# u0 and u1 with the paired matmul: both products with the weights' high part in one 416-column matmul, halves copied by ScalarE and added by GpSimd

## The chip, the cores and the metric

The kernel runs on one core of a Trainium2 chip. The metric is the device time of one execution in microseconds (us), lower is better. The core has four compute engines that matter here, each with its own queue of instructions: TensorE (PE in the rows, PEld for its weight loads), VectorE (DVE), ScalarE (ACT) and GpSimd (POOL). SyncE (SP) issues the DMAs that stream the weights. The engines meet only at semaphores.

## The reference

The reference is two transformer-like blocks over 256 tokens of width 2048 in fp32. The change touches the first block's expert layer (PEER), which picks 16 of 16,384 experts for each of 8 heads:

```python
def block(args):
    tb, ib, gb = args
    act = jax.nn.gelu(jnp.einsum('thkd,td->thk', u[ib], tb), approximate=False)
    return jnp.einsum('thk,thkd->td', gb * act, v[ib])
```

The kernel computes this densely for 208 of the tokens: for every expert `gelu(u . t)`, times a gate that is zero where the expert was not picked, times `v`. The 16,384 experts are 8 rounds of 2048. The other 48 tokens are gathered row by row and are not touched by the change.

## The kernel before

**Units.** All weights come as one stream of units, each 128 x 2048 fp32 (1 MB), through four buffers `raw`. A unit of round r is named u_r (the product with `u`) or e_r (with `v`); there are 16 units of each. The order of the stream is wq (query projection), u0, u1, e0, e1, then u2, e2, u3, e3 and so on. For each unit the weights are split in two parts of reduced precision: ScalarE writes `w_hi` (a rounded copy, line 674), VectorE writes `w_lo = raw - w_hi` (line 1117). There are two buffers of each, so the split of unit k+2 can begin only when TensorE has finished unit k. The activations are split the same way and lie in `a1_both` as [tile, half, token].

**Matmuls.** A unit is 16 tiles. For every tile three products are added into one PSUM bank: high weights by high activations, high by low, low by high. `feature_unit` (lines 1880 to 1882) issues three matmuls of 208 columns, each with its own weight load. `paired_unit` (lines 1902, 1903 and 1908) issues one of 416 columns for both products with `w_hi`, whose halves land side by side in the bank, and one of 208 columns for `w_lo`, added to the second half; the halves must be added afterwards. Rounds 2 to 7, e0 and e1 already use `paired_unit`; u0 and u1 use `feature_unit`. `paired_unit` issues the last tile's 416-column matmul at the very end, behind the optional `between(kt)` hook, and puts `mm_done` on it.

**Order of the work around u0 and u1.** Every engine's order is fixed by the program.

- VectorE in u0 finishes the top-16 search of the query keys (lines 1429 to 1451) and then makes the picks (lines 1489 to 1506), with the `w_lo` of one unit between them now and then (`fill`).
- In units 1 to 11 of u1, gates are built for 52 groups of 4 tokens, five groups to a unit. For a group VectorE makes one-hot tiles `pick_b` (line 1532) and four `pick_a` (line 1537), TensorE multiplies them (`gate_group`, line 2194) after tiles 2, 5, 8, 11 and 15 of the unit, and ScalarE moves the bank to `stage` (line 911). VectorE's order in a unit is: two groups, the `w_lo` of the next unit, three groups. Every fourth group ScalarE also sends `stage` to DRAM and copies a part into `gbuf`.
- ScalarE's order in a unit of u1 is: the first four groups' evictions, GELU of the unit from the bank (line 927; in u0 line 896), `w_hi` of unit k+2, the fifth eviction.
- GpSimd issues the 36 small DMAs that turn the picks (lines 598 to 600) and the loads of gates into `gbuf` (line 604). The gates of round 0 for tiles 8 to 15 are loaded when all of them are in DRAM. VectorE multiplies gates into act0 (`gated0`, lines 1555, 1567, 1570) in the last units of u1: one call ahead of the `w_lo` of unit 13 and one behind it, then one behind each of the next two, and into act1 during e0 (`gated1`).

Of the kernel before, what the change touches and what calls it, by code (L numbers as in the profile page):

```python
# [15 lines left out]
F32 = mybir.dt.float32  # L16
# [111 lines left out]
def build(nc, x_in, mem_in, stream, cols_in, consts_in, rows_in, wide_in, wdtf_in, keys_in,  # L128
          rel_in, onehot_in, u_rows, v_rows, out):
    ctx = ExitStack()  # L130
    with ctx:
        base = [-(-nc.sbuf_base // 32) * 32]

        def at(name, shape, dt, offset):
            return nc.alloc_sbuf_tensor_at(name, shape, dt, offset=offset)
# [79 lines left out]

        act0 = at("act0", [P, KT, T], F32, work_at)
# [72 lines left out]
        s_small = sem("s_small")  # L289
        s_dtf = sem("s_dtf")  # L290
# [245 lines left out]
        def _(pool):  # L536
# [55 lines left out]

            eng.wait_ge(idx_done, 1)
# [18 lines left out]

            for i in range(2):
                eng.wait_ge(g_write[i], 16 * ((TBLOCKS + 1 - i) // 2))
            load_gates(0, 2)
            load_gates(0, 3)
            for r in range(1, 3):
                for g in range(4):
                    eng.wait_ge(g_used, 16 * (r - 1) + 4 * (g + 1))
                    load_gates(r, g)  # L620
# [47 lines left out]
        def _(act):  # L668
# [226 lines left out]
            def gelu0(g, j):  # L895
                eng.activation(act0[:, g * 4 + j, 0:TD], bank[j][:, 0:TD], ACT.Gelu).then_inc(bank_free, 1)
            eng.wait_ge(s_xw, 16)
            feature("u0", 16, 0, gelu0, unroll=True)
# [23 lines left out]
            for k in range(16):  # L922
                u, groups = UNIT0["u1"] + k, GATES_UNIT.get(k, [])
                for q in groups[:4]:
                    evict_group(q)
                eng.wait_ge(mm_done, u + 1)
                eng.activation(act1[:, k, 0:TD], bank[k % 4][:, 0:TD], ACT.Gelu).then_inc(bank_free, 1)
                ahead(u)
                for q in groups[4:]:
                    evict_group(q)  # L930
            for name in ("e0", "e1"):
                for k in range(16):
                    ahead_first(UNIT0[name] + k)
                    ahead_rest(UNIT0[name] + k)
# [175 lines left out]
        def _(dve):  # L1110
# [446 lines left out]
            def gated0(g):  # L1557

                if g >= 2:
                    eng.wait_ge(g_full[g], 16)  # L1560
                for j in range(4):
                    weigh(act0[:, 4 * g + j, 0:TD], g, j)
# [10 lines left out]
            def gated1(k):  # L1573
# [3 lines left out]
                if k % 4 == 0:  # L1577
                    eng.wait_ge(g_full[k // 4], 16 * (1 + (k >= 8)))
                weigh(act1[:, k, 0:TD], k // 4, k % 4)
# [286 lines left out]
        def _(pe):  # L1866
# [308 lines left out]
            feature("u0", 16, a1, c0=G)  # L2175
# [21 lines left out]
            for k in range(16):  # L2197
# [10 lines left out]
                feature_unit(k, a1, between=between, c0=G)  # L2208
# [292 lines left out]
```

## Time and profile before

| what | us |
|---|---|
| median of 3 runs | 3144.41 (3139.47 to 3147.73) |
| the profiled execution | 3141.73 |
| its span | 3139.9 |
| TensorE busy, matmul | 3028.0 (96%) |
| VectorE busy | 2257.9 (72%) |
| ScalarE busy | 1426.4 (45%) |
| GpSimd busy | 180.2 (6%) |

The profile shows one execution, so durations are compared with 3141.73 us, of which the span is 3139.9. Busy time of TensorE counts overlapping matmuls and says little of how much it could still gain. The first unit of u0 ends near 552 us, the last of u1 at 791 us; these 240 us are 8% of the span, and all that the change touches.

### The profile page before, as it was taken

Reading aid. Unit: us, or ns where it says so; the run is one execution under the profiler, and the core shown is the slowest. Engines: PE = TensorE matmul, PEld = TensorE weight load, DVE = VectorE, ACT = ScalarE, POOL = GpSimd, SP = SyncE. Lnnn points to the kernel's source line nnn. Section 1 sums busy time; section 2 is a strip of 40 time slices with the busy share of each in tenths; the row PEclk is TensorE's granted clock in tenths of the full one; section 3 lists DMA queues with packets and bytes.
Section 4 is the critical chain, followed back from the end, with each engine's and each line's share of the span. In section 5 each row is a group of like instructions: output and inputs, shape, how many; then the busy total and the mean of one; then the engine's idle time right before and its main releaser. Section 6 shows DMA issues by size and latency. Waiting matters only on the chain.

```text
span 3139.9 us, 49787 instructions
## 1 busy us (share of the span) xinstructions
PE 3028.0 (96%) x19428; PEld 2811.4 (90%) x19428; DVE 2257.9 (72%) x3201; ACT 1426.4 (45%) x1762; POOL 180.2 (6%) x223
## 2 busy tenths in 40 slices
PE   7999999999998999999999999999898999999998
PEld 7899889999997999999999999998787888888887
DVE  4766559999866988888888877687655646555564
ACT  4465443366444454545454555343444333333333
POOL 1000000020000111111111100000000000000000
PEclk9999999999998999999999999999899999999999
DMA  5444454456778999999999864544343555555553
GB/s 203 174 147 139 157 200 151 169 202 234 246 254 246 361 343 355 346 349 347 349 346 351 307 265 175 189 161 148 134 164 131 187 188 187 191 188 193 190 187 134
DMA packets 101661, 705.49 MB, mean 225 GB/s; under 512 B 13320, under 2 KB 13344, under 8 KB 17728
## 3 DMA queue, kind: packets, MB, share of 16 engines
q1 hardware_dynamic: 77472, 562.07, 49.6%
q0 software_dynamic: 22192, 128.10, 11.9%
q10 hardware_dynamic: 1872, 13.63, 1.1%
q8 instruction: 80, 1.31, 0.2%
q14 instruction: 45, 0.37, 0.0%
HBM read 685.46 MB, written 18.24 MB: 224 GB/s over the span
## 4 chain that ended last, share of the span: by engine, by line
PE 83%; DVE 11%; ACT 3%; DMA 2%; issue 1%; POOL 0%; ACTq 0%; DVEq 0%; SPq 0%
PE bank L1902 27%; PE bank L1903 14%; PE bank L1930 6%; PE bank L1931 6%; PE bank L1932 6%; PE bank L1880 6%; PE bank L1882 6%; PE bank L1881 6%; DVE w_lo L1117 4%; PE bank L1908 2%; DMA set_rows<-xw_scratch 1%; DVE pick_a L1537 1%; ACT w_hi L674 1%; PE bank L1994 1%; DVE pick_b L1532 1%
## 5 line engine op out<-in xcount | busy, mean ns | idle before, releaser
L1117 DVE TENSOR_TENSOR w_lo<-raw,w_hi 128x2048 fp32r<-128x2048 f32 x532 | 1218.2, 2290 | 541.5 <-ACT w_hi L674 516.7
L1902 PE MATMUL bank<-a_both,w_hi 128*128 128x416 f32 (+1 forms) x3840 | 1227.2, 377 | 22.2 <-DVE w_lo L1117 18.1
L1903 PE MATMUL bank<-a_both,w_lo 128*128 128x208 f32 (+1 forms) x4096 | 1041.0, 264 | 0.0
L1902 PEld LDWEIGHTS bank<-a_both,w_hi 128*128 128x128 f32 x3840 | 723.4, 188 | 77.4 <-issue 21.2
L1903 PEld LDWEIGHTS bank<-a_both,w_lo 128*128 128x128 f32 x4096 | 780.4, 191 | 7.1
L674 ACT ACTIVATE w_hi<-raw 128x2048 fp32r<-128x2048 f32 x308 | 588.4, 1911 | 396.8 <-PE bank L1932 378.6
L1880 PE MATMUL bank<-a_both,w_hi 128*128 128x256 f32 (+1 forms) x1984 | 570.7, 288 | 21.2 <-DVE w_lo L1117 14.1
L687 ACT ACTIVATE w_hi<-raw 128x1536 fp32r<-128x1536 f32 x224 | 333.8, 1490 | 518.2 <-PE bank L1903 499.8
L1881 PE MATMUL bank<-a_both,w_hi 128*128 128x256 f32 (+1 forms) x1984 | 559.8, 282 | 0.0
L1882 PE MATMUL bank<-a_both,w_lo 128*128 128x256 f32 (+1 forms) x1984 | 559.5, 282 | 0.0
L1880 PEld LDWEIGHTS bank<-a_both,w_hi 128*128 128x128 f32 x1984 | 383.3, 193 | 28.4 <-issue 11.8
L1881 PEld LDWEIGHTS bank<-a_both,w_hi 128*128 128x128 f32 x1984 | 383.5, 193 | 0.3
L1882 PEld LDWEIGHTS bank<-a_both,w_lo 128*128 128x128 f32 x1984 | 383.3, 193 | 0.0
L1930 PE MATMUL bank<-w_hi,a_both 128*128 128x512 f32 x960 | 378.8, 395 | 4.3 <-DVE a_both L1790 3.4
L1932 PE MATMUL bank<-w_hi,a_both 128*128 128x512 f32 x960 | 375.9, 392 | 0.0
L1931 PE MATMUL bank<-w_lo,a_both 128*128 128x512 f32 x960 | 375.8, 391 | 0.0
L1930 PEld LDWEIGHTS bank<-w_hi,a_both 128*128 128x128 f32 x960 | 181.7, 189 | 43.6 <-issue 5.0
L1932 PEld LDWEIGHTS bank<-w_hi,a_both 128*128 128x128 f32 x960 | 181.5, 189 | 38.4
L1931 PEld LDWEIGHTS bank<-w_lo,a_both 128*128 128x128 f32 x960 | 181.6, 189 | 37.1
L1902 PE MATMUL bank<-e_both,w_hi 128*128 128x416 f32 x480 | 146.0, 367 | 0.0
L693 ACT ACTIVATE w_hi<-raw 128x512 fp32r<-128x512 f32 x224 | 138.3, 617 | 0.0
L1903 PE MATMUL bank<-e_both,w_lo 128*128 128x208 f32 x512 | 127.1, 258 | 0.0
(327 smaller groups left out, 2534.7 us busy)
## 6 DMA issues: line engine op xcount, KB each, us to landing
raw<-stream_dram SPq DMA_DIRECT2D x532, 1024.0 KB, 4.8
gates_scratch<-stage ACTq DMA_DIRECT2D x13, 1024.0 KB, 4.4
gbuf<-gates_scratch POOLq DMA_DIRECT2D x30, 416.0 KB, 7.0
x<-x_dram SPq DMA_DIRECT2D x2, 1024.0 KB, 6.8
x_scratch<-x POOLq DMA_DIRECT2D x1, 2048.0 KB, 11.4
set_rows<-xw_scratch POOLq DMA_DIRECT2D x2, 1024.0 KB, 22.2
mem<-mem_dram POOLq DMA_DIRECT2D x1, 2048.0 KB, 10.0
xm<-x_scratch POOLq DMA_DIRECT2D x1, 2048.0 KB, 12.6
```

The source lines that it names most:

```text
L674: eng.activation(w_hi[k % SPLIT][:, :], raw[:, k % RAW, :], ACT.Copy).then_inc(hi_done, 1)
L687: eng.activation(w_hi[k % SPLIT][:, 0:PART], raw[:, k % RAW, 0:PART], ACT.Copy)
L693: eng.activation(w_hi[k % SPLIT][:, PART:UNIT], raw[:, k % RAW, PART:UNIT], ACT.Copy).then_inc(hi_done, 1)
L1117: eng.tensor_tensor(w_lo[k % SPLIT][:, :], raw[:, k % RAW, :], w_hi[k % SPLIT][:, :].bitcast(F32), ALU.subtract).then_inc(split_done, 1)
L1880: mm(o, hi[:, ks], tile(0, kt), start=kt == 0, stop=False)
L1881: mm(o, hi[:, ks], tile(1, kt), start=False, stop=False)
L1882: last = mm(o, lo[:, ks], tile(0, kt), start=False, stop=kt == KT - 1)
L1902: mm(o, hi[:, ks], pair, start=kt == 0, stop=False)
L1903: inst = mm(o2, lo[:, ks], pair[:, 0, :], start=False, stop=False, skip_group_check=True)
L1930: mm(o, tile(0, k0 + k)[:, ts], hi[:, ns], start=first and k == 0, stop=False)
L1931: mm(o, tile(0, k0 + k)[:, ts], lo[:, ns], start=False, stop=False)
L1932: last = mm(o, tile(1, k0 + k)[:, ts], hi[:, ns], start=False, stop=end and k == 3)
```

## The change

u0 and u1 use `paired_unit` on `a1_both`. ScalarE no longer applies GELU to the bank: `copy_half` copies all 416 columns of the bank into one of two buffers `halves`, waits for its own copy and then frees the bank. GpSimd's `add_half` adds the two halves into act0 or act1, and ScalarE's `gelu_half` applies GELU in place one unit later. GpSimd's queue now has the adds of the first 18 units ahead of the 36 small DMAs, those of units 18 to 28 ahead of the two loads of gates, and those of 29 to 31 ahead of the following loads. VectorE waits for `gelu_done` before it multiplies gates in.

```diff
+            def add_half(n):
+                eng.wait_ge(half_copied, n + 1)
+                two = halves[:, n % 2, :]
+                eng.tensor_tensor((act0, act1)[n // 16][:, n % 16, 0:TD], two[:, 0:TD], two[:, TD:2 * TD], ALU.add)\
+                    .then_inc(half_added, 1)
+            for n in range(18):
+                add_half(n)
             eng.wait_ge(idx_done, 1)
...
+            for n in range(18, 16 + LAST_GROUP + 2):
+                add_half(n)
             for i in range(2):
                 eng.wait_ge(g_write[i], 16 * ((TBLOCKS + 1 - i) // 2))
             load_gates(0, 2)
             load_gates(0, 3)
+            for n in range(16 + LAST_GROUP + 2, 32):
+                add_half(n)
...
-            def gelu0(g, j):
-                eng.activation(act0[:, g * 4 + j, 0:TD], bank[j][:, 0:TD], ACT.Gelu).then_inc(bank_free, 1)
+            def copy_half(n):
+                eng.wait_ge(mm_done, UNIT0["u0"] + n + 1)
+                if n >= 2:
+                    eng.wait_ge(half_added, n - 1)
+                eng.activation(halves[:, n % 2, 0:2 * TD], bank[n % 4][:, 0:2 * TD], ACT.Copy).then_inc(half_copied, 1)
+                eng.wait_ge(half_copied, n + 1)
+                eng.sem_inc(bank_free, 1)
+            def gelu_half(n):
+                eng.wait_ge(half_added, n + 1)
+                dst = (act0, act1)[n // 16][:, n % 16, 0:TD]
+                eng.activation(dst, dst, ACT.Gelu).then_inc(gelu_done, 1)
             eng.wait_ge(s_xw, 16)
-            feature("u0", 16, 0, gelu0, unroll=True)
+            for n in range(16):
+                copy_half(n)
+                ahead(UNIT0["u0"] + n)
+                if n >= 1:
+                    gelu_half(n - 1)
...
-                eng.wait_ge(mm_done, u + 1)
-                eng.activation(act1[:, k, 0:TD], bank[k % 4][:, 0:TD], ACT.Gelu).then_inc(bank_free, 1)
+                copy_half(16 + k)
                 ahead(u)
+                gelu_half(15 + k)
...
-            feature("u0", 16, a1, c0=G)
+            feature("u0", 16, a1_both, unit=paired_unit, c0=G)
...
-                feature_unit(k, a1, between=between, c0=G)
+                paired_unit(k, a1_both, between=between, c0=G)
```

On TensorE, in u1, the end of a unit with gate groups. Before (`w_hi_51` and `w_hi_50` are the two buffers, so the change of name is the start of the next unit; `mm_done` is on the last L1882):

```order
L1882 MATMUL bank<-a_both,w_lo_53 128x208
L1880 MATMUL bank<-a_both,w_hi_51 128x208
L1881 MATMUL bank<-a_both,w_hi_51 128x208
L1882 MATMUL bank<-a_both,w_lo_53 128x208
L2194 MATMUL bank<-pick_a,pick_b 128x128 [waits oha_done,g_evict,ohb_done]
L2194 MATMUL bank<-pick_a,pick_b 128x128 [waits oha_done] x3
L1880 MATMUL bank<-a_both,w_hi_50 128x208 [waits bank_free,split_done]
L1881 MATMUL bank<-a_both,w_hi_50 128x208
```

The same place with the change, where `mm_done` is on L1945:

```order
L1939 MATMUL bank<-a_both,w_hi_51 128x416
L1940 MATMUL bank<-a_both,w_lo_53 128x208 x2
L2231 MATMUL bank<-pick_a,pick_b 128x128 [waits oha_done,g_evict,ohb_done]
L2231 MATMUL bank<-pick_a,pick_b 128x128 [waits oha_done] x3
L1945 MATMUL bank<-a_both,w_hi_51 128x416
L1939 MATMUL bank<-a_both,w_hi_50 128x416 [waits bank_free,split_done]
L1940 MATMUL bank<-a_both,w_lo_52 128x208
```

The unit's last matmul now stands behind the fifth gate group; before, it stood ahead of it.

On GpSimd, around the two loads of round 0's gates (`gbuf<-gates_scratch`). Before:

```order
L599 DMA row_gate<-picked 16x16
L600 DMA row_rs<-stat 16x1
L604 DMA gbuf<-gates_scratch 128x13x64 [waits g_write1,g_write0]
L604 DMA gbuf<-gates_scratch 128x13x64
L604 DMA gbuf<-gates_scratch 128x13x64 [waits g_used] x8
```

With the change:

```order
L612 DMA row_gate<-picked 16x16
L613 DMA row_rs<-stat 16x1
L601 TENSOR_TENSOR act_124<-halves 128x208 [waits half_copied] x11
L617 DMA gbuf<-gates_scratch 128x13x64 [waits g_write1,g_write0]
L617 DMA gbuf<-gates_scratch 128x13x64
L601 TENSOR_TENSOR act_124<-halves 128x208 [waits half_copied] x3
L617 DMA gbuf<-gates_scratch 128x13x64 [waits g_used] x8
```

The loads now stand behind the add of unit 28, which is unit 12 of u1, and the later ones behind that of its unit 15.

## Rows read from the trace of the kernel before

**Rows 1.** The page: shares of the chain that ended last, by engine.
```profile
PE 83%; DVE 11%; ACT 3%; DMA 2%; issue 1%; POOL 0%; ACTq 0%; DVEq 0%; SPq 0%
```
**Rows 2.** Timeline of ScalarE, end of u1 (start, duration, what, idle before).
```profile
785.65 0.34 ACT L927 ACTIVATE act<-bank 128x208 f32<-128x208 f32 x1 [3.21 <-PE bank L1882]
...
785.89 1.91 ACT L674 ACTIVATE w_hi<-raw 128x2048 fp32r<-128x2048 f32 x1
...
791.01 0.34 ACT L927 ACTIVATE act<-bank 128x208 f32<-128x208 f32 x1 [3.21 <-PE bank L1882]
```
**Rows 3.** Groups by line, 1050 to 1100 us, units of paired matmuls.
```profile
L1903 PE MATMUL bank<-a_both,w_lo 128*128 128x208 f32 x168 | 41.7, 258 | 0.0
```
**Rows 4.** Timeline of VectorE in u0: the w_lo that waited for w_hi.
```profile
584.80 2.29 DVE L1117 TENSOR_TENSOR w_lo<-raw,w_hi 128x2048 fp32r<-128x2048 f32 x1 [0.62 <-ACT w_hi L674]
...
590.16 2.29 DVE L1117 TENSOR_TENSOR w_lo<-raw,w_hi 128x2048 fp32r<-128x2048 f32 x1 [1.48 <-ACT w_hi L674]
...
595.52 2.29 DVE L1117 TENSOR_TENSOR w_lo<-raw,w_hi 128x2048 fp32r<-128x2048 f32 x1 [1.99 <-ACT w_hi L674]
...
647.95 2.29 DVE L1117 TENSOR_TENSOR w_lo<-raw,w_hi 128x2048 fp32r<-128x2048 f32 x1 [3.43 <-ACT w_hi L674]
```
**Rows 5.** Groups by line and shape, ScalarE: plain copies out of a bank.
```profile
L765 ACT ACTIVATE fox_t<-bank 128x384 f32<-128x384 f32 x16 | 7.8, 487 | 0.3
...
L1030 ACT ACTIVATE v<-bank 128x512 f32<-128x512 f32 x4 | 2.2, 596 | 7.9 <-PE bank L1932 7.9
```
**Rows 6.** Timeline of VectorE inside u1: two successive w_lo.
```profile
698.49 2.29 DVE L1117 TENSOR_TENSOR w_lo<-raw,w_hi 128x2048 fp32r<-128x2048 f32 x1
...
708.86 2.29 DVE L1117 TENSOR_TENSOR w_lo<-raw,w_hi 128x2048 fp32r<-128x2048 f32 x1
```
**Rows 7.** Timeline, same unit: TensorE's last product and fifth group, ScalarE behind them.
```profile
705.91 0.27 PE L1882 MATMUL bank<-a_both,w_lo 128*128 128x208 f32 x1
...
706.02 1.07 PE L2194 MATMUL bank<-pick_a,pick_b 128*128 128x128 f32 x8
...
706.84 0.34 PE L1880 MATMUL bank<-a_both,w_hi 128*128 128x208 f32 x1
...
706.68 0.34 ACT L927 ACTIVATE act<-bank 128x208 f32<-128x208 f32 x1
...
706.92 1.91 ACT L674 ACTIVATE w_hi<-raw 128x2048 fp32r<-128x2048 f32 x1
```
**Rows 8.** Windows: busy us (instructions) by engine, TensorE's clock, DMA share, GB/s.
```profile
572.00:578.00 6.00, 4.37 (x31) 4.20 (x31) 5.93 (x22) 2.14 (x2) 0.00 (x0) 0.85 0.23 68
...
660.00:670.00 10.00, 9.60 (x86) 9.63 (x86) 10.00 (x26) 6.86 (x8) 10.00 (x21) 1.00 0.59 212
...
700.00:710.00 10.00, 9.73 (x87) 9.59 (x87) 10.00 (x27) 7.42 (x9) 0.00 (x0) 1.00 0.80 303
...
760.00:770.00 10.00, 8.28 (x60) 8.14 (x59) 5.15 (x10) 3.81 (x7) 0.00 (x0) 0.83 0.55 210
```
**Rows 9.** Timeline of TensorE: matmuls behind three of its waits.
```profile
575.28 0.36 PE L1880 MATMUL bank<-a_both,w_hi 128*128 128x208 f32 x1 [1.63 <-DVE w_lo L1117]
...
660.40 1.17 PE L2194 MATMUL bank<-pick_a,pick_b 128*128 128x128 f32 x8 [1.40 <-DVE pick_a L1537]
...
763.44 1.59 PE L2194 MATMUL bank<-pick_a,pick_b 128*128 128x128 f32 x8 [1.72 <-DVE pick_a L1537]
```
**Rows 10.** Timeline of GpSimd and VectorE behind the last gate group.
```profile
770.29 3.56 POOL L604 DMA_DIRECT2D gbuf<-gates_scratch  x3 [100.05 <-DMA gates_scratch<-stage]
...
779.54 1.22 DVE L1555 TENSOR_TENSOR act<-act,gbuf 128x208 f32<-128x208 f32 x4
```
**Rows 11.** The page, DMA issues: the loads of gates, us to landing last.
```profile
gbuf<-gates_scratch POOLq DMA_DIRECT2D x30, 416.0 KB, 7.0
```
**Rows 12.** Groups by line, GpSimd: the nearest to an add of 208 columns.
```profile
L569 POOL MEMSET qk_pad<- 64x1024 f32 x4 | 3.8, 948 | 19.0 <-PE bank L2011 18.8
...
L550 POOL TENSOR_TENSOR stat<-stat 128x2 f32<-128x2 f32 x3 | 2.2, 723 | 0.2
```

More of the change, by code:

```diff
@@ L214, in build @@
         cross_t = at("cross_t", [P, 2, 512], F32, work_at + 20480)
+        halves = at("halves", [P, 2, 512], F32, tmp_at)
         act0 = at("act0", [P, KT, T], F32, work_at)
@@ L289, in build @@
         s_small = sem("s_small")
+        half_copied = sem("half_copied")
+        half_added = sem("half_added")
+        gelu_done = sem("gelu_done")
         s_dtf = sem("s_dtf")
@@ L925, in _ @@
                     evict_group(q)
-                eng.wait_ge(mm_done, u + 1)
-                eng.activation(act1[:, k, 0:TD], bank[k % 4][:, 0:TD], ACT.Gelu).then_inc(bank_free, 1)
+                copy_half(16 + k)
                 ahead(u)
+                gelu_half(15 + k)
                 for q in groups[4:]:
                     evict_group(q)
+            gelu_half(31)
             for name in ("e0", "e1"):
@@ L1560, in gated0 @@
                     eng.wait_ge(g_full[g], 16)
+                eng.wait_ge(gelu_done, 4 * g + 4)
                 for j in range(4):
@@ L1578, in gated1 @@
                     eng.wait_ge(g_full[k // 4], 16 * (1 + (k >= 8)))
+                eng.wait_ge(gelu_done, 16 + k + 1)
                 weigh(act1[:, k, 0:TD], k // 4, k % 4)
```

## The prediction

> **What bounds the kernel now.** I read the chain of waits first, then the timelines of the 240 us that the change touches. The chain runs through TensorE for 83% and VectorE for 11% [rows 1], which is true of the whole and not of u0 and u1. Where TensorE is alone the bound, at the end of u1, ScalarE's GELUs stand 791.01 - 785.65 = 5.36 us apart and sit idle 3.21 us for TensorE between them [rows 2]: that is a unit of 48 matmuls of 208 columns, 0.112 us each. A unit of paired matmuls costs less: 168 of its second matmuls in 50 us is 0.298 us a tile, 4.76 us a unit [rows 3]. So a unit saves 0.60 us of TensorE, and 32 units 19 us, if nothing else sets their pace.
>
> Something else does. In u0 only four of the `w_lo` subtractions waited for ScalarE, 0.62, 1.48, 1.99 and 3.43 us [rows 4]; between them VectorE worked on the top-16 search and the picks without a pause, and TensorE waited for it. In u1 two successive `w_lo` stand 708.86 - 698.49 = 10.37 us apart without idle time before either [rows 6], and VectorE is busy 10.00 of 10 us [rows 8]. Units 1 to 11 of u1, a third of the work touched, go at VectorE's pace. Only the last four units of u1 and some of u0 go at TensorE's.
>
> **u0.** The removed weight loads give 0.60 us a unit. ScalarE's path from the end of a unit to `w_hi` grows: now GELU holds it back by 785.89 - 785.65 = 0.24 us [rows 2]; a copy of 416 columns lies between 487 ns for 384 and 596 ns for 512 [rows 5], some 0.52 us, and the wait for its own end adds perhaps 0.09 us. So 0.61 in place of 0.24, 0.37 us later. The four waiting `w_lo` gain so: the first 0.60 - 0.37 = 0.23 us, the second 1.20 - 0.37 = 0.83, the third 1.80 - 0.37 = 1.43 (each has one more faster unit behind it, and these stay under the waits of 0.62, 1.48 and 1.99). From there VectorE is the bound again and carries the 1.43 along; the fourth can give 0.5 more, if TensorE's clock holds. The term is -1.4 us, at best -2, at worst 0.
>
> **Units 1 to 10 of u1.** VectorE's work does not change, so TensorE's saving buys nothing here. But the event that lets ScalarE begin `w_hi` moves. Before, it is the end of the last product, 705.91 + 0.27 = 706.18, and the fifth gate group is issued behind it, at 706.02 [rows 7]. Now the last 416-column matmul stands behind that group. The group holds TensorE for 706.84 - 706.02 = 0.82 us; the seven tiles between VectorE's `w_lo` and it are 7 x 0.037 = 0.26 us faster (0.335 less 0.298 a tile). The last matmul begins where the next unit's first began, less that, 706.84 - 0.26 = 706.58, and lasts 0.34 us for 208 columns and some 0.1 more for 416. That puts the end at 707.0. The copy, the own wait and the handoff bring `w_hi` to start at 707.0 + 0.06 + 0.61 = 707.7, and after 1.91 us [rows 7] it is done at 709.6. VectorE wants it at 708.86 [rows 6]: today it is done at 708.83, and this unit's `w_hi` began as late as 706.92 only because the copy into `gbuf` stood ahead of the GELU at 706.68; in the other units there is about 0.4 us to spare. So each unit's `w_lo` comes up to 0.75 us late, and VectorE has no idle time to take it from. What is queued behind it is everything: the next three groups on VectorE, TensorE's third group, the next `w_hi`. The delay feeds no further (the next unit meets the same sum), so it is a constant per unit. I take 0.6 us, since the handoffs and the 0.1 in it are guesses; bounds 0.2 and 0.9. This falls on the `w_lo` issued in units 2 to 10: 9 x 0.6 = +5.4 us. In unit 11 TensorE already waits 1.72 us behind the same chain [rows 9]; there the whole 0.82 + 0.37 counts, less 0.4 us for the unit's faster tiles: +0.7.
>
> **The end of u1.** GpSimd loads the gates of tiles 8 to 15 from 770.29 on [rows 10]; they land 7.0 us after issue [rows 11], before VectorE wants them at 779.54. Now the add of unit 12 stands ahead. That unit ends near 774.9 - 0.5 on the same scale; with the copy (0.6) and the add (0.6) the first load is issued near 775.6, 5.3 us later, and lands near 782.6. VectorE stands 3 us at its gate multiplication, and behind it is the `w_lo` of unit 15, done near 788 in place of 785, where TensorE wants it at 785.6. The unit runs 0.6 us faster, so e0 would begin 1.9 us late; but the `w_lo` of e0's first unit stands behind the next gate multiplication as well and is late by about 2.5, and a fall of the clock behind a stall of this size can add 1.6. I take +3.0, bounds 0 (loads land in 5) and +6 (they land with the stream in the way). Four more loads now start at e0 and land just about when `gated1` first wants them; VectorE has 0.5 us a unit to spare there: 0 to 1, counted in the bounds.
>
> **The adds on GpSimd.** No row shows an add of 208 columns. Nearest are a memset of 1024 columns at 948 ns and arithmetic on two at 723 [rows 12]; I take 0.6 us, with 0.2 and 1.5 as ends. Two buffers and a GELU one unit behind hide that: a unit lasts 5 us or more. ScalarE's 32 GELUs come behind `w_hi`, where it has idle time. What the adds may do to VectorE is not in the trace: no elementwise instruction of GpSimd reads memory beside VectorE for long. Bounds: 0 and the whole add in each of some 26 units at VectorE's pace, 16 us. I take +1, near the bottom, because in u1 the add falls right ahead of the new stall, which absorbs it.
>
> The Trainium skill, "SBUF — State Buffer", section "Who interferes with whom", says that a VectorE instruction with two SBUF inputs and a GpSimd instruction that reads SBUF exclude each other for the whole instruction. By it each add could hold up a `w_lo` or a `pick_b` by the add's length, once a unit, which is the upper end above; that is a rival below. No row of before can confirm it.
>
> **Sum.** -1.4 + 5.4 + 0.7 + 3.0 + 1.0 = +8.7 us on the profiled execution's 3141.73. Its span is 3139.9 and the rest, 1.8 us, does not change. The profiled execution lies 2.7 us under the median of the runs, so I add the sum to the median: 3144.4 + 8.7 = 3153.
>
> **The rivals.**
>
> - *Faster: VectorE's pace does not rule.* If `w_hi` of the gate units still arrives before VectorE asks for it, and the loads of gates land in time, the two positive terms go. What is left is u0's 1.4 to 2 us and four units at the end with up to 0.4 each (5.36 down to 4.95, the chain copy 0.61, `w_hi` 1.91, `w_lo` 2.29 and handoffs of 0.15): -4 us, 3140. The full 19 us, 3125, would need TensorE to be the bound everywhere; rows 6 and 8 speak against it. It decides at 0.4 us of spare time per unit, against an added 1.2. For it speaks only that the handoffs are guesses. A little of its chance goes to a gain past 9.4 us that I cannot place.
> - *The clock falls in the gate units.* TensorE needs 16 x 0.298 + 5 x 0.9 = 9.3 us of a unit that now lasts 11.0, so it waits 1.7 us in each, about 1.4 of them for its third group, which stands behind the `w_lo`. A wait of 1.63 us in u0 was followed by a stretch of granted clock 0.85, and one of 1.72 us by 0.83 [rows 8, 9]; a wait of 1.40 us at 660.40 left the clock at 1.00. If the lower level is granted for some 3.3 us of a unit, half of that, 1.6 us, goes straight into the late `w_hi`: 9 x 1.6 = 15, total +24, 3168. The wait is at the edge of what the rows show.
> - *The adds block VectorE.* If an add costs VectorE its whole length in the units of u0 and in part of u1, +8 to +10 more: +17, 3162. It needs the adds to meet two-input work; in u0 much of VectorE's work has one input.
> - *The gate units lose little (0.2 us each) and the loads cost one or two.* Then all cancels: +2, 3146.
>
> **How the numbers follow.** The forecast has 0.55, from 3147 to 3160 by its own bounds; the clock 0.15; the adds 0.10; the small loss 0.08; faster 0.12. What a measurement of this kernel can tell from no change is 0.3%, or 9.4 us: 3135 to 3153.8. Above it lie the clock, the adds and four tenths of the forecast: 0.15 + 0.10 + 0.22 = 0.47. Below it lies half of the faster case, 0.06, which runs from 3125 to 3140. Within it lie the rest of the forecast, the small loss and the other half: 0.33 + 0.08 + 0.06 = 0.47. The range of 8 in 10 leaves out most of the faster case and the worst of the clock: 3141 to 3170.
>
> **What would show it.** In the profile after: units of paired matmuls at 4.76 to 5.0 us at the end of u1; `w_lo` in the gate units about 11.0 us apart, each with an idle time before it that ScalarE's `w_hi` ends; `w_hi` starting 0.6 us behind a copy that starts behind the fifth group; VectorE idle some 3 us at a gate multiplication released by a DMA; the granted clock in 660 to 760 us (1.00 for the forecast, 0.85 to 0.95 for the second rival). Wrong it is if `w_lo` stays 10.4 us apart, or if VectorE's own instructions get longer than 2.29 and 0.69 us.

## The result: 13 us slower, and where the profile shows it

| | before | changed |
|---|---|---|
| median, us | 3144.53 (3139.31 to 3151.17, 12 runs) | 3157.64 (3154.51 to 3166.35, 12 runs) |
| the profiled execution, us | 3141.73, span 3139.9 | 3154.51, span 3152.7 |

The ratio is 1.0043, with an interval of 1.0034 to 1.0053: 13.1 us slower. That is more than the 0.3% that a measurement of this kernel can tell from no change, and it is inside the forecast's range (3141 to 3170), 4.6 us above the forecast of 3153.

The page of the changed kernel: the engines' busy time, the chain's shares, and the loads of gates.

```profile
PE 3011.8 (96%) x18916; PEld 2791.3 (89%) x18916; DVE 2265.6 (72%) x3201; ACT 1442.8 (46%) x1794; POOL 214.1 (7%) x255
...
PE 81%; DVE 11%; ACT 3%; DMA 2%; issue 2%; POOL 0%; ACTq 0%; DVEq 0%; SPq 0%; POOLq 0%
...
gbuf<-gates_scratch POOLq DMA_DIRECT2D x30, 416.0 KB, 8.1
```

TensorE's share of the chain falls from 83% [rows 1] to 81%: its work became shorter and the program did not. The loads land after 8.1 us in place of 7.0 [rows 11].

The pace is best read from the `w_lo` subtractions, since every unit has one. Here is by how much later than in the profile of before they start, at the borders of the stages (offsets at the two ends of a stage, and what the stage adds; all of one profiled execution each):

| stage, by the `w_lo` of before | before, start | changed, start | added |
|---|---|---|---|
| u0, first | 550.15 | 548.05 | |
| u0 to here | 657.11 | 656.15 | +1.1 |
| gate units, nine intervals | 750.25 | 756.04 | +6.7 |
| unit 11 | 760.14 | 767.08 | +1.2 |
| the end of u1, into e0 | 796.64 | 806.21 | +2.6 |
| steady to here | 960.62 | 970.09 | -0.1 |

That is 11.6 us over the stretch that the change touches. The profiled execution had entered u0 2.1 us earlier than that of before, and lost about 3 us more in three places behind the stretch. The part on what is open takes these up.

**The gate units.** VectorE's timeline over one unit (start, duration, what, in brackets the idle time before it and what ended it):

```profile
700.85 2.29 DVE L1152 TENSOR_TENSOR w_lo<-raw,w_hi 128x2048 fp32r<-128x2048 f32 x1 [0.31 <-ACT w_hi L691]
703.06 0.69 DVE L1567 TENSOR_TENSOR pick_b<-consts,pickT 128x512 f32<-128x512 f32 x1
703.66 1.11 DVE L1572 TENSOR_SCALAR pick_a<-consts,pickT 128x128 f32<-128x128 f32 x4
...
709.57 0.69 DVE L1567 TENSOR_TENSOR pick_b<-consts,pickT 128x512 f32<-128x512 f32 x1
710.17 1.43 DVE L1572 TENSOR_SCALAR pick_a<-consts,pickT 128x128 f32<-128x128 f32 x4
711.88 2.29 DVE L1152 TENSOR_TENSOR w_lo<-raw,w_hi 128x2048 fp32r<-128x2048 f32 x1 [0.28 <-ACT w_hi L691]
```

Two `w_lo` stand 711.88 - 700.85 = 11.03 us apart, against 10.37 [rows 6]. There are two losses in it. The second `w_lo` waits 0.28 us for `w_hi`, where before it waited for nothing. And the four `pick_a` ahead of it take 1.43 us, where the other four sets of the unit take 1.11. Together 0.28 + 0.32 = 0.60; the remaining 0.07 is that the `w_lo` no longer starts into the tail of the `pick_a`. Where VectorE does not wait, an instruction starts some 0.08 us ahead of the end of the one before it: 703.06 + 0.69 - 703.66 = 0.09 in the rows above.

The same unit on TensorE, ScalarE and GpSimd:

```profile
707.95 1.07 PE L2231 MATMUL bank<-pick_a,pick_b 128*128 128x128 f32 x8
708.77 0.44 PE L1945 MATMUL bank<-a_both,w_hi 128*128 128x416 f32 x1
...
709.25 0.52 ACT L917 ACTIVATE halves<-bank 128x416 f32<-128x416 f32 x1 [0.31 <-PE bank L1945]
709.94 1.91 ACT L691 ACTIVATE w_hi<-raw 128x2048 fp32r<-128x2048 f32 x1 [0.17 <-ACT halves L917]
...
709.84 0.90 POOL L601 TENSOR_TENSOR act<-halves 128x208 f32<-128x208 f32 x1 [10.15 <-ACT halves L917]
```

The last matmul of the unit (line 1945) stands behind the fifth gate group (line 2231), ends at 709.21, the copy starts at 709.25 and takes 0.52 us, and `w_hi` starts 0.17 us behind its end, because ScalarE waits there for its own copy. `w_hi` ends at 711.85 and VectorE starts at 711.88. GpSimd's add begins at 709.84, beside the last `pick_b` and `pick_a` of the unit.

**The end of u1.** GpSimd and VectorE:

```profile
780.05 1.47 POOL L601 TENSOR_TENSOR act<-halves 128x208 f32<-128x208 f32 x1 [4.22 <-ACT halves L917]
781.47 2.58 POOL L617 DMA_DIRECT2D gbuf<-gates_scratch  x2
...
788.80 1.33 DVE L1590 TENSOR_TENSOR act<-act,gbuf 128x208 f32<-128x208 f32 x4 [2.01 <-DMA gbuf<-gates_scratch]
...
792.03 2.28 DVE L1152 TENSOR_TENSOR w_lo<-raw,w_hi 128x2048 fp32r<-128x2048 f32 x1
```

The loads are issued at 781.47 in place of 770.29 [rows 10]; 6.7 us of this is what the kernel had lost by then (its `w_lo` at 778.75 is the one at 772.02 before). VectorE stands 2.01 us at its gate multiplication. The add ahead of the loads took 1.47 us beside a `w_lo`; an add with nothing of that kind beside it takes 0.63.

**The clock.** Windows of the changed kernel (length, busy time of PE, PEld, DVE, ACT and POOL with instructions, granted clock, DMA share, GB/s):

```profile
660.00:670.00 10.00, 9.00 (x70) 8.70 (x68) 9.72 (x24) 7.74 (x9) 4.86 (x10) 1.00 0.52 207
700.00:710.00 10.00, 8.52 (x65) 8.25 (x64) 9.69 (x25) 7.24 (x11) 0.16 (x1) 1.00 0.66 249
...
780.00:785.00 5.00, 3.91 (x18) 3.81 (x19) 4.96 (x14) 2.18 (x2) 3.99 (x3) 0.75 0.51 169
```

TensorE is busy 8.52 of 10 us where it was 9.73 [rows 8]. In each of these units it waits 1.48 or 1.49 us for its third gate group, and the clock stays at 1.00. At the end of u1 it falls, to 0.75 in the five microseconds from 780 on; before, it fell to 0.83 from 760 to 770 [rows 8].

### The profile page after: what moved, and what is told of

Same layout as the page of the kernel before. It is cut to its first block, busy times and chain, and to the rows that moved or that the text cites. A ratio compares the mean times of both kernels' runs of the same rounds, so it can differ in the third digit from the quotient of the medians.

```text
span 3152.7 us, 48895 instructions
## 1 busy us (share of the span) xinstructions
PE 3011.8 (96%) x18916; PEld 2791.3 (89%) x18916; DVE 2265.6 (72%) x3201; ACT 1442.8 (46%) x1794; POOL 214.1 (7%) x255
## 3 DMA queue, kind: packets, MB, share of 16 engines
q8 instruction: 77, 1.26, 0.2%
## 4 chain that ended last, share of the span: by engine, by line
PE 81%; DVE 11%; ACT 3%; DMA 2%; issue 2%; POOL 0%; ACTq 0%; DVEq 0%; SPq 0%; POOLq 0%
PE bank L1939 27%; PE bank L1940 14%; PE bank L1967 6%; PE bank L1968 6%; PE bank L1969 6%; PE bank L1917 5%; PE bank L1919 5%; PE bank L1918 5%; DVE w_lo L1152 4%; PE bank L1945 2%; ACT w_hi L691 2%; DMA set_rows<-xw_scratch 1%; PE bank L2231 1%; PE bank L2031 1%; DVE tmp L1336 1%
## 5 line engine op out<-in xcount | busy, mean ns | idle before, releaser
L1939 PE MATMUL bank<-a_both,w_hi 128*128 128x416 f32 (+1 forms) x4320 | 1387.2, 379 | 43.3 <-DVE w_lo L1152 39.2
L1940 PE MATMUL bank<-a_both,w_lo 128*128 128x208 f32 (+1 forms) x4608 | 1171.2, 264 | 0.0
L1939 PEld LDWEIGHTS bank<-a_both,w_hi 128*128 128x128 f32 x4320 | 817.1, 189 | 103.4 <-issue 39.0
L1917 PE MATMUL bank<-a_both,w_hi 128*128 128x256 f32 x1472 | 423.8, 288 | 13.6 <-DVE w_lo L1152 7.5
L1918 PE MATMUL bank<-a_both,w_hi 128*128 128x256 f32 x1472 | 417.2, 283 | 0.0
L1919 PE MATMUL bank<-a_both,w_lo 128*128 128x256 f32 x1472 | 417.0, 283 | 0.0
L1917 PEld LDWEIGHTS bank<-a_both,w_hi 128*128 128x128 f32 x1472 | 283.0, 192 | 19.3 <-DVE w_lo L1152 8.5
L1918 PEld LDWEIGHTS bank<-a_both,w_hi 128*128 128x128 f32 x1472 | 283.3, 192 | 0.3
```

Source lines behind the costliest of these rows:

```text
L1917: mm(o, hi[:, ks], tile(0, kt), start=kt == 0, stop=False)
L1918: mm(o, hi[:, ks], tile(1, kt), start=False, stop=False)
L1919: last = mm(o, lo[:, ks], tile(0, kt), start=False, stop=kt == KT - 1)
L1939: mm(o, hi[:, ks], pair, start=kt == 0, stop=False)
L1940: inst = mm(o2, lo[:, ks], pair[:, 0, :], start=False, stop=False, skip_group_check=True)
```

## Experiments

Nine kernels, each timed beside the kernel before. "Unit" below is the distance of two `w_lo` in the gate units: 10.35 us in the kernel before and 11.04 us in the changed one. "The stretch" is the part up to 960 us, read from the trace as in the table above. The quotient of two medians can differ by up to 0.1% from the ratio given.

| run | median, us | before beside it | ratio and interval |
|---|---|---|---|
| e1_late | 3148.45 | 3142.72 | 1.0017 (1.0006 to 1.0028) |
| e2_adds | 3148.30 | 3142.72 | 1.0018 (1.0007 to 1.0028) |
| e3_early | 3154.25 | 3142.72 | 1.0027 (1.0018 to 1.0037) |
| e4_writeonly | 3156.37 | 3142.72 | 1.0040 (1.0029 to 1.0052) |
| e5_loads | 3160.50 | 3143.12 | 1.0045 (1.0032 to 1.0058) |
| e6_defer | 3154.38 | 3143.12 | 1.0038 (1.0023 to 1.0053) |
| e7_all | 3152.15 | 3143.12 | 1.0019 (1.0008 to 1.0029) |
| e8_last4 | 3146.12 | 3143.12 | 1.0006 (0.9995 to 1.0017) |
| e9_ceiling | 3144.78 | 3143.52 | 1.0000 (0.9991 to 1.0009) |

### One suspected cost at a time, put into the kernel before

**e1_late: only the order at the end of a unit.**

```diff
                     mm(o, hi[:, ks], tile(1, kt), start=False, stop=False)
+                    if between and kt == KT - 1:
+                        between(kt)
                     last = mm(o, lo[:, ks], tile(0, kt), start=False, stop=kt == KT - 1)
```

> The kernel before with one edit: in u1's gate units the last of the 48 matmuls, which carries mm_done, is issued behind the fifth gate group in place of ahead of it. Nothing else of the change. Theory (late mm_done): w_hi ready 0.8 us later per unit, of which about 0.4 us was spare, so w_lo in the gate units 10.7 to 10.9 us apart in place of 10.35, each behind an idle time ended by w_hi; +4 to +5 us over the gate units and +0.8 in unit 11: total 3149 to 3150. Rival (GpSimd's adds alone lengthen the gate units): 10.35 us apart, no idle time, total 3144.

Measured: 5.7 us on the medians, 4.6 over the stretch of the trace. Two `w_lo`, one unit apart:

```profile
708.93 2.29 DVE L1117 TENSOR_TENSOR w_lo<-raw,w_hi 128x2048 fp32r<-128x2048 f32 x1 [0.36 <-ACT w_hi L674]
...
719.73 2.29 DVE L1117 TENSOR_TENSOR w_lo<-raw,w_hi 128x2048 fp32r<-128x2048 f32 x1 [0.36 <-ACT w_hi L674]
```

They stand 10.80 us apart, 0.45 more than before, and each waits 0.36 us for `w_hi`. The nine intervals lose 4.1 us. Nothing else of the change is in this kernel, so the place of the last matmul makes this stall by itself. Unit 11 loses 0.9.

**e2_adds: only adds on GpSimd**, reading constants and writing to memory that nobody reads.

```diff
+            def dummy_add(n):
+                eng.wait_ge(bank_free, 4 * ROUND0["u0"] + 4 + n + 1)
+                own.do(eng.tensor_tensor(halves[:, n % 2, 0:TD], consts[:, 0:TD], consts[:, TD:2 * TD], ALU.add))
```

> The kernel before with one addition: GpSimd adds two 208-column pieces of the constants into a scratch buffer when each of the 29 units u0 0 to u1 12 has been read out; the matmuls, ScalarE and the data stay as before. Theory (a GpSimd instruction that reads memory holds up VectorE's): in the gate units one group of four pick_a of 1.4 us in place of 1.1 per unit, w_lo 10.65 to 10.7 us apart with no idle time, +3.5 us there; in u0 2 to 2.5 us, since some of VectorE's work there has two inputs; total +5 to +6, 3150. Rival (the late mm_done is the whole loss): 10.35 us apart and 3144 to 3145.

Measured: 5.6 us on the medians, 5.4 over the stretch: 1.9 in u0, 3.9 in the gate units, and 0.4 given back at the end. Of the 1.9, four multiplications by `onehot` make 1.3; the rest came with a granted clock of 0.66 from 630 to 635. VectorE and GpSimd in one of the gate units:

```profile
719.97 0.68 DVE L1541 TENSOR_TENSOR pick_b<-consts,pickT 128x512 f32<-128x512 f32 x1
720.58 1.56 DVE L1546 TENSOR_SCALAR pick_a<-consts,pickT 128x128 f32<-128x128 f32 x4
...
721.09 0.71 POOL L596 TENSOR_TENSOR halves<-consts 128x208 f32<-128x208 f32 x1 [8.98 <-ACT act L936]
```

The four `pick_a` take 1.56 us where the add runs beside them, against 1.11: 0.45 us lost in a unit of 10.80, with no idle time before the `w_lo`. An add of 0.7 us costs VectorE something over half of its length, and where VectorE sets the pace the program loses that.

### One suspected cost at a time, taken out of the changed kernel

**e3_early: the last matmul ahead of the fifth group again.**

```diff
-                    if between:
+                    if between and not last:
                         between(kt)
                 mm(o, hi[:, ks], pair, start=False, stop=True).then_inc(mm_done, 1)
+                if between:
+                    between(KT - 1)
```

> The changed kernel with one edit: the paired unit's last 416-column matmul, with mm_done, is issued ahead of the fifth gate group. Theory (two terms): VectorE's idle time of 0.28 us before each w_lo goes, the 0.31 us of longer pick_a stays: w_lo 10.7 us apart in place of 11.04, -3 us over the gate units and about -1 in unit 11; total 3153 to 3154. If the late mm_done were the only cause: 10.35 us apart, -6 to -7, 3151. If it were no cause: 11.04 and 3157.6.

Measured: the wait for `w_hi` is gone and most units take 10.66 to 10.68 us. 0.3 us of the 0.69 stays, the add beside the `pick_a`. The gate units lose 3.3 us in place of 6.7. Of this only a part is seen in the whole stretch (8.9 us), since the profiled execution lost 1.5 us in u0 under a granted clock of 0.67 from 640 to 645.

**e4_writeonly: the add becomes a write without reads.** The halves are not added: the output is not the reference's.

```diff
-                eng.tensor_tensor((act0, act1)[n // 16][:, n % 16, 0:TD], two[:, 0:TD], two[:, TD:2 * TD], ALU.add)\
-                    .then_inc(half_added, 1)
+                eng.memset((act0, act1)[n // 16][:, n % 16, 0:TD], 0.5).then_inc(half_added, 1)
```

> The changed kernel with GpSimd's add replaced by a memset of the same 208 columns: the two halves are not added (the activations of the dense tokens are a constant), GpSimd writes but reads nothing. Theory (GpSimd's reads hold up VectorE, and the late w_hi is hidden in part behind that): pick_a groups all 1.11 us, so VectorE asks for w_hi 0.3 to 0.4 us sooner and waits for it 0.6 us in place of 0.28; w_lo stays about 11.0 us apart in the gate units; u0 gains 2 to 2.5 us against the changed kernel. Total 3155. Rival (the two losses simply add): 10.65 us apart, -3.5 us more, 3151 to 3152. If writes hold up VectorE as reads do: nothing changes, 3157.6.

```profile
708.37 0.68 DVE L1566 TENSOR_TENSOR pick_b<-consts,pickT 128x512 f32<-128x512 f32 x1
708.97 1.11 DVE L1571 TENSOR_SCALAR pick_a<-consts,pickT 128x128 f32<-128x128 f32 x4
710.69 2.29 DVE L1151 TENSOR_TENSOR w_lo<-raw,w_hi 128x2048 fp32r<-128x2048 f32 x1 [0.61 <-ACT w_hi L690]
...
708.63 0.27 POOL L601 MEMSET act<- 128x208 f32 x1 [10.77 <-ACT halves L916]
...
651.10 0.69 DVE L1557 COPY pickT<-bank 128x512 f32<-128x512 f32 x1 [1.15 <-PE bank L2219]
...
650.00:652.00 2.00, 2.00 (x10) 1.97 (x10) 0.90 (x2) 1.97 (x3) 0.00 (x0) 0.50 1.04 438
```

The sets of `pick_a` take 1.11 us again (one 1.14), and the wait for `w_hi` grows to 0.61 us. The unit stays at 11.04. So the two losses lie on top of one another: the add takes 0.3 us out of the time in which VectorE would have waited anyway. That is why e4 gives back nothing in these units, though it removes one of the two losses. This kernel is also the cleanest measure of the stall alone: 6.3 us in the gate units, 1.15 in unit 11, 2.4 at the end, and 0.0 in u0, 9.8 together. With the adds it is the 11.6 of the changed kernel, 1.8 more: 1.1 in u0, 0.4 to 0.5 once in the gate units, 0.2 at the end.

The 0.0 and the 1.1 in u0 need a correction. By the `w_lo` at 645.69 this execution had gained 0.6 us on before, where the changed kernel had lost 1.15: 1.7 us between them.
**e5_loads: the loads of gates one add earlier.**

```diff
-            for n in range(18, 16 + LAST_GROUP + 2):
+            for n in range(18, 16 + LAST_GROUP + 1):
                 add_half(n)
```

> The changed kernel with one edit: on GpSimd the add of unit 28 (u1's unit 12) stands behind the two loads of round 0's gates, not ahead of them. Theory (the queue order costs the tail 2 to 2.6 us): VectorE's wait of 2.01 us for the load of gates goes, the w_lo of u1's unit 15 stands 5.3 to 5.8 us behind that of unit 14 in place of 7.5, and e0 begins 2 us sooner than in the changed kernel; 3155.5. Rival (the loads are late whatever stands ahead, because of the stream): the wait stays above 1 us and the total does not move, 3157.6.

Measured: the wait at the gate multiplication is gone, and from the third `w_lo` of the end of u1 into e0 the kernel adds 0.6 us where the changed one adds 2.4. But the total is no better, 1.0045 against 1.0043, and 3160.5 us where 3155.5 was expected. The conversions of this kernel, and one of its gate units:

```profile
779.99 1.54 DVE L1603 CAST e_both<-act 128x208 fp32r<-128x208 f32 x4 [1.91 <-DMA gates_scratch<-stage]
...
784.91 1.66 DVE L1590 TENSOR_TENSOR act<-act,gbuf 128x208 f32<-128x208 f32 x4
...
685.00:690.00 5.00, 5.00 (x30) 4.96 (x29) 4.41 (x14) 1.68 (x3) 0.75 (x2) 0.69 0.97 338
```

The four conversions take 1.54 us in place of the 0.80 of other sets, beside GpSimd's issue of the loads, and the granted clock was 0.85 and 0.81 in the ten microseconds ahead of 780. Up to the first `w_lo` of the end of u1 that costs 1.1 us more than in the changed kernel, so that the whole end of u1 adds 2.0 in place of 2.6: of the 1.8 us gained, 0.6 is left. And in one gate unit the granted clock was 0.69 for 5 us; the interval with it was 1.4 us longer than the same interval of the changed kernel. This is the second rival's event. It occurred once in this execution and in none of the gate units of the changed kernel's.

**e6_defer: ScalarE's wait for its own copy behind `w_hi`.**

```diff
                 ahead(u)
+                free_half(16 + k)
                 gelu_half(15 + k)
```

(`free_half` is the wait and the count of `bank_free`, taken out of `copy_half`; the same in u0.)

> The changed kernel with one edit: ScalarE waits for its own copy and frees the bank behind the w_hi of the unit, not ahead of it. Theory (ScalarE's path of copy, own wait and w_hi counts in full while VectorE waits for w_hi): w_hi starts 0.25 us sooner behind the copy's start, VectorE's 0.28 us of idle time before w_lo falls to nearly 0, w_lo 10.75 to 10.8 us apart in the gate units, -2.5 us over them and under 1 us in unit 11 and behind: total 3154.5. Rival (the group ahead of mm_done is all there is to it, ScalarE's share is hidden): 11.04 apart, 3157.6.

Measured: no wait before most `w_lo`, 10.75 us a unit, and 4.3 us lost in the gate units in place of 6.7. The whole stretch adds 10.6 us in place of 11.6, since this execution lost 1.3 in u0 under a granted clock of 0.66 (640 to 645) and 0.9 more than the changed kernel at the end of u1, where the clock was 0.66 from 770 to 775. The ratio, 1.0038, cannot be told from the changed kernel's 1.0043; the gain is seen in the gate units of the trace alone.

### All of them, and the bound

**e7_all: e3, e5, e6, and the later loads spread between the adds.** The edit is the sum of these three diffs, with one add ahead of each of the four loads that follow.

> The changed kernel with three edits together: the last matmul ahead of the fifth gate group, ScalarE's own wait behind w_hi, and the loads of gates on GpSimd ahead of the adds of units 28 to 31, one add ahead of each later load. Theory (what is left is only the adds' reads against VectorE): 0.33 to 0.37 us a gate unit, 3.3 in all, none in unit 11, 1 to 2 in u0, the tail as before or 0.4 better: 3148 to 3149, still slower than before. Rival (the gain of the paired matmul comes through once its order is mended): 3143 or less.

Measured: 10.67 us in most units, nothing lost in unit 11, 1.1 at the end; 6.3 us over the stretch, of which 1.2 fell in u0 under a lower clock. The ratio is 1.0019: more than half of the loss is mended, and the kernel is still slower than before. The median, 3152.15, lies 3 us above the expectation; this execution lost 5.4 us behind the stretch (see what is open).

**e8_last4: the paired matmul only in the last four units of u1**, which the prediction took for TensorE's [rows 2]; the rest as before. The copy's own wait stands behind `w_hi` here, and the first two loads of gates ahead of the adds.

```diff
-                feature_unit(k, a1, between=between, c0=G)
+                if k < 12:
+                    feature_unit(k, a1, between=between, c0=G)
+                else:
+                    paired_unit(k, a1_both, between=between, c0=G)
```

> The kernel before with the paired matmul, the copy, the add and the late GELU in units 12 to 15 of u1 alone, the loads of gates first in GpSimd's queue. These are the only units in a row that go at TensorE's pace before. Theory (VectorE needs 5.32 us for each of the first three of them, so that TensorE's 0.5 us a unit is not bought): e0 begins 0 to 0.7 us sooner, total 3142 to 3144, the same as before. Rival (the saving is real there): 2 us and more sooner.

Measured: no gain, and over the end of u1 a loss of about 1 us, where a gain of 0 to 0.7 was expected: two `w_lo` there stand 5.64 us apart where 5.32 was the distance before. Beside the adds VectorE's conversions and products become longer (0.96 us for four conversions in this kernel, 0.80 without an add beside them).

```profile
789.74 0.96 DVE L1594 CAST e_both<-act 128x208 fp32r<-128x208 f32 x4
```

A later pair stands 5.93 us apart. The kernel before shows why nothing could be gained here:

```profile
777.34 2.29 DVE L1117 TENSOR_TENSOR w_lo<-raw,w_hi 128x2048 fp32r<-128x2048 f32 x1
...
782.66 2.28 DVE L1117 TENSOR_TENSOR w_lo<-raw,w_hi 128x2048 fp32r<-128x2048 f32 x1
```

VectorE has no idle time before either of them, and they stand 5.32 us apart, against TensorE's 5.36. The unit had 0.04 us to give on VectorE, and the adds took more.

**e9_ceiling: e7 with the write in place of the add.** The halves are not added.

> The changed kernel with the three mends of order (last matmul ahead of the fifth gate group, ScalarE's own wait behind w_hi, loads of gates first) and with GpSimd's add replaced by a memset of the same columns, so that the halves are not added and GpSimd reads nothing. It shows what the paired matmul could bring in u0 and u1 if the adds cost VectorE nothing. Theory (VectorE sets the pace, TensorE's 19 us are not bought): w_lo in the gate units 10.35 us apart as before, u0 0.6 to 1.5 us shorter, the tail within 0.5 us of before; e0 begins 1 to 2 us sooner, total 3141 to 3144, the same as before. Rival (the reads were what hid a real gain): 3138 or less.

```profile
707.14 2.29 DVE L1156 TENSOR_TENSOR w_lo<-raw,w_hi 128x2048 fp32r<-128x2048 f32 x1
...
717.49 2.29 DVE L1156 TENSOR_TENSOR w_lo<-raw,w_hi 128x2048 fp32r<-128x2048 f32 x1
```

10.35 us a unit, as before, with nothing waited for. u0 is 1.3 us faster, everything else within 0.1: -1.3 us over the stretch, and a ratio of 1.0000 (0.9991 to 1.0009). This kernel has every saving of TensorE and nearly none of the costs that were found, and it gains nothing that can be measured; its execution lost 3.0 us behind the stretch, which is taken up under what is open. Against e7, which differs in the add alone, the trace shows 7.6 us less; 1.2 of it is e7's fall of the clock in u0, so 6.4 goes to the add against the shorter write. So once the stalls are mended the adds are most of what is left, and TensorE's 19 us are not there to be had, since VectorE sets the pace.

## Why the prediction was right or wrong, step by step

| step | forecast | changed kernel | a write in place of the add (e4) |
|---|---|---|---|
| u0 | -1.4 | +1.1 | 0.0 |
| gate units | +5.4 | +6.7 | +6.3 |
| unit 11 | +0.7 | +1.2 | +1.15 |
| end of u1 | +3.0 | +2.6 | +2.4 |
| adds | +1.0 | in the rows above | 1.8 is the difference, 2.4 without e4's fall of the clock |
| sum | +8.7 | +11.6 | +9.8 |

**What bounds u0 and u1: right for units 1 to 11, wrong for the end of u1.** That VectorE's pace rules units 1 to 11 was read from two rows [rows 6, 8]; e9 shows it, where TensorE's whole saving changes nothing. The last four units were taken for TensorE's alone, from ScalarE's rows [rows 2]. VectorE needs 5.32 of their 5.36 us, and e9, whose adds are gone, gains nothing there. The sum put no gain there, so the slip moved only the rival that the kernel becomes faster, which counted up to 0.4 us for each of the four.

**The stall of the gate units: right in its mechanism.** The forecast had 0.6 us a unit from the last matmul behind the fifth group, the longer copy and the own wait. In e4, where nothing covers it, the wait is 0.60 to 0.66 us; e1 shows the first of the parts alone (0.36), e3 takes that part out and the wait is gone, e6 takes out the own wait and it is gone from most units. The copy took 0.52 us as read between two shapes [rows 5]; the own wait 0.17 where 0.09 was taken. The term came out 1.3 us too small (6.7 for 5.4): by e4's 6.3, 0.9 of it is the stall itself, most of that the 0.07 to 0.1 us of overlap that goes with every wait and was not in the term; 0.4 is the adds' share.

**Unit 11: right in kind, too small.** The parts named give 0.82 + 0.37 - 0.4 = 0.8, put down as 0.7; 1.15 was lost, as `w_lo` waited 2.23 us in place of 1.10. The 0.4 us that the faster tiles were to give back does not show; no run takes it apart.

**u0: wrong, the term that missed.** The forecast let the gain grow by 0.60 us with each waiting `w_lo` to 1.43 at the third ("each has one more faster unit behind it"). The changed kernel:

```profile
583.06 2.29 DVE L1152 TENSOR_TENSOR w_lo<-raw,w_hi 128x2048 fp32r<-128x2048 f32 x1 [0.52 <-ACT w_hi L691]
...
587.90 2.29 DVE L1152 TENSOR_TENSOR w_lo<-raw,w_hi 128x2048 fp32r<-128x2048 f32 x1 [0.96 <-ACT w_hi L691]
...
593.35 2.29 DVE L1152 TENSOR_TENSOR w_lo<-raw,w_hi 128x2048 fp32r<-128x2048 f32 x1 [2.07 <-ACT w_hi L691]
...
585.19 0.52 ACT L917 ACTIVATE halves<-bank 128x416 f32<-128x416 f32 x1 [1.97 <-PE bank L1945]
...
585.49 0.45 PE L1939 MATMUL bank<-a_both,w_hi 128*128 128x416 f32 x1 [0.33 <-DVE w_lo L1152]
...
597.88 2.61 DVE L1537 TENSOR_TENSOR onehot<-onehot,top_f 128x2048 f32<-128x2048 f32 x1
```

The distances of the three `w_lo` are 4.84 and 5.45 us, against 5.36 and 5.36 [rows 4]. The first faster unit gives 0.52, the second gives nothing: TensorE itself now waits 0.33 us for a `w_lo` (585.49). The chain from a copy over `w_hi` to the end of `w_lo` is 590.19 - 585.19 = 5.00 us, which is longer than the 4.84 of a unit. The forecast had this chain for the end of u1 (4.95, in the first rival) and did not set it against the paired unit in u0. So 0.5 us is gained where 1.4 was forecast. In the changed kernel the adds take more than the gain: 0.45 us at the first one, and 0.32 on each of four multiplications by `onehot` (2.61 in the row, 2.29 before). e4, which has no adds, had gained 0.6 before its clock fell; e9, with the own wait moved as well, reaches -1.3.

**The adds: the size was too low.** The forecast took +1, and gave as the reason that in u1 the new stall absorbs the add. That part held: against e4's the stall of 0.61 is 0.28 in the changed kernel, as the `pick_a` grow. What was put too low is u0, where no stall absorbs anything: 1.7 of the 2.4 us (0.45 and four times 0.32). One more place was missed. GpSimd issues 36 small DMAs for the picks at 0.5 us each, and with an add ahead of them these now run on to 683; the next add waits behind them and falls into the middle of a unit.

```profile
681.04 1.47 DVE L1572 TENSOR_SCALAR pick_a<-consts,pickT 128x128 f32<-128x128 f32 x4
682.43 0.68 DVE L1567 TENSOR_TENSOR pick_b<-consts,pickT 128x512 f32<-128x512 f32 x1
683.03 1.44 DVE L1572 TENSOR_SCALAR pick_a<-consts,pickT 128x128 f32<-128x128 f32 x4
...
688.26 1.43 DVE L1572 TENSOR_SCALAR pick_a<-consts,pickT 128x128 f32<-128x128 f32 x4
...
683.18 0.54 POOL L613 DMA_DIRECT2D row_rs<-stat  x1
683.74 0.64 POOL L601 TENSOR_TENSOR act<-halves 128x208 f32<-128x208 f32 x1
687.75 1.08 POOL L601 TENSOR_TENSOR act<-halves 128x208 f32<-128x208 f32 x1 [3.37 <-ACT halves L917]
```

Three sets of `pick_a` are long in this unit instead of one, and it loses 1.2 us instead of 0.7. The first of the three stands beside the small DMAs and not beside an add; no run says why it is long, since the sets beside the earlier ones take 1.11. The prediction named longer instructions of VectorE as a sign that it was wrong, and by this sign the term for the adds is wrong. The total was not far off because the term is small in either case, and because the misses of u0 (2.5 us) and of the gate units (1.3) still fit into a range of 29 us.

The Trainium skill, "SBUF — State Buffer", section "Who interferes with whom", has a VectorE instruction with two inputs in SBUF and a GpSimd instruction that reads SBUF exclude each other for a whole instruction. The runs agree that they contend (`onehot` 2.61 in place of 2.29; an add of 0.63 us stretched to 1.47 beside a `w_lo`), but as measured an add of 0.63 us costs VectorE 0.3 to 0.45, not its length. The same section counts `tensor_scalar` and `cast` among the instructions that can contend with GpSimd, when their operands meet the conditions of its two-port modes; the long `pick_a` and the conversion of 1.54 us in e5 fit that, though no run separates the ports from another cause.

**The end of u1: right in its mechanism, with the wait too large and other losses left out.** The wait of VectorE was forecast at 3 us and is 2.01. Less the 6.7 us that the kernel was late by then, the loads were issued at 774.7, where 775.6 was forecast, and VectorE was released 7.3 us behind that issue. It also asked 0.5 us later than forecast, since a gate multiplication took 1.66 us beside an add in place of 1.22:

```profile
780.95 1.66 DVE L1590 TENSOR_TENSOR act<-act,gbuf 128x208 f32<-128x208 f32 x4
```

A second one at 794.23 took as long. With these two the three intervals behind 778.75 add 3.1 us; 0.2 us is gained ahead of them and 0.2 behind. e5 takes the loads out of this order: the wait goes and 1.8 us with it, of which 1.1 is lost in other places.

**The rivals.** The clock did not fall in the changed kernel's gate units. That it can is seen in e5. The adds do hold up VectorE, but for 1.8 to 2.4 us beyond what the stall absorbs, and not for 8 to 10; where no stall absorbs them (e7 against e9) it is 6.4. "Faster" fell: the whole saving is worth -1.3 us even where nothing is paid for it (e9). "The gate units lose little" fell with the distance of 11.04 us.

**What is open.** Behind the touched stretch the changed kernel's execution loses another 1.2 us up to 1156 (2.1 near 1045, with 0.9 gained ahead of it), 0.9 near 1750 and 1.0 net behind 2400. Between 960 and 1156 us the other kernels' executions added -0.9 (e1), +1.0 (e2 and e8), +1.4 (e6), +3.0 (e9), +3.1 (e3), +4.8 (e4), +5.4 (e7) and +5.6 us (e5) there. In the changed kernel:

```profile
1048.60 2.29 DVE L1668 CUSTOM_DVE_ANT_0 got<-got,set_rows 128x2048 f32<-128x2048 f32 x1 [2.04 <-DMA got<-u_rows_dram,row_idx]
```

Such a wait of VectorE for gathered rows, 1.95 to 2.75 us long, stands at this place in all eight kernels with the paired matmul at the end of u1 (the changed one and e3 to e9), and in none of the three without it (before, e1, e2). These are single executions of each kernel, but so clean a split speaks against mere scatter of the transfers. What in the change delays these rows is not shown; no run takes this part alone. So the 1.5 us by which the 13.1 exceeds the stretch's 11.6 may be a cost of the change that the prediction did not hold. It may also be why the medians of e4, e5 and e7 lie further above before than their stretches.

## What to carry to other kernels

Before a saving on the busiest engine is counted, find the engine that has no idle time in the stretch, and set the two distances beside each other: a saving of 0.6 us a unit on TensorE was worth nothing where VectorE ran 10.00 of 10 us. Do this for every stage, also where another engine seems to be alone the bound: the last units of u1 had 0.04 us between the two. Then follow the event that the other engines wait for, not the work: moving the last matmul behind one gate group, an edit with no work in it, cost 0.45 us in every unit. And where work moves to an engine that seems idle, ask what it does to its neighbour's instructions at that moment; e4 differs from the changed kernel, and e9 from e7, in one small instruction, a shorter write in place of an add, and apart from falls of the clock that was worth 2.4 and 6.4 us.

## What the runs showed of the hardware

- An fp32 add of 128x208 on GpSimd takes 0.63 us by itself, 0.90 beside a `pick_b`, and up to 2.43 us beside VectorE's long instructions on two tensors. VectorE's four instructions with one tensor and two per-partition scalars took 1.43 to 1.56 us beside it, against 1.11.
- A short write costs VectorE less: a memset of 0.27 us left `pick_b` and `pick_a` at 0.68 and 1.11 in most units of e4, and made three sets of `pick_a` 1.25 to 1.26 us long in e9.
- ScalarE's copy of 416 columns out of a bank: 0.52 us. Waiting for its own end before the next instruction: 0.17 us of idle time, and the overlap of the two besides.
- The clock did not follow the idle time in a simple way. In e7 TensorE was busy 3.95 of 5 us from 635 on, and the next 5 us were granted 0.66:

```profile
635.00:640.00 5.00, 3.95 (x26) 3.63 (x25) 4.93 (x3) 2.74 (x4) 1.52 (x2) 1.00 0.47 197
640.00:645.00 5.00, 4.28 (x18) 4.18 (x19) 4.97 (x3) 1.57 (x2) 1.08 (x1) 0.66 0.57 210
```

In the changed kernel it was busy less in the same stretch, and kept the full clock:

```profile
635.00:640.00 5.00, 3.25 (x22) 2.95 (x21) 4.97 (x3) 2.85 (x4) 1.47 (x1) 1.00 0.24 102
640.00:645.00 5.00, 5.00 (x35) 4.96 (x35) 3.59 (x2) 0.91 (x3) 0.04 (x1) 1.00 0.78 233
```

One such fall cost 1.2 to 1.5 us here (e3, e6, e7), as much as the whole gain that u0 had to give, and 0.57 in e4; a forecast of a stretch with waits of this size has to carry it as a chance.
